# Two tables of places: where 28 mixing steps per tile stand between the steps of a decoder layer's large matmuls

### What is the reference?

```python
h = rms_norm(x, norm_mix_g);  z = h @ w_in                    # 1024 -> 2560 columns
# RWKV-7 half: 8 heads x 64, token shift, decay, delta-rule state, norm, bonus, gate
def step(state, inp):
    r_t, w_t, k_t, v_t, kk_t, a_t = inp
    sa = einsum('bhvk,bhk->bhv', state, -kk_t)
    state = (state * w_t[:, :, None, :] + sa[..., None] * (kk_t * a_t)[:, :, None, :]
             + v_t[..., None] * k_t[:, :, None, :])
    return state, einsum('bhvk,bhk->bhv', state, r_t)
# attention half: 8 query heads, 2 kv heads x 64, window 128, sinks, relative bias
swa_out = swa_sink_attention(zq, zk, zvv, sinks, rel_bias)
x = x + concatenate([rwkv_out, swa_out]) @ w_out
u = rms_norm(x, norm_mlp_g)
x = x + square(relu(u @ w_ff_up)) @ w_ff_down                 # 1024 -> 4096 -> 1024
e = rms_norm(p @ ple_proj, ple_norm_g)
x = x + e * sigmoid(x @ ple_gate)
return rms_norm(x, final_norm_g)
```

### What was edited?

Only the numbers in the two tables change, none of the code that reads them. Both keep 112 entries (4 tiles x 28 steps). Beside the projections most steps move to earlier places, by up to 12; beside `fin` they move by up to 8 in either direction. For the runs of equal numbers: beside the projections, before, steps 1 to 5 of tile 0 share place 6, steps 17 to 20 of tile 2 place 90, steps 1 to 5 of tile 3 place 98, steps 17 to 20 of tile 3 place 114. After, tile 0 has steps 18 to 20 at 28 and 21 to 25 at 29, tile 1 steps 18 to 23 at 56, tile 2 steps 18 to 24 at 85, tile 3 steps 18 to 20 at 113.

```diff
--- before.py
+++ after.py
@@ -180,14 +180,14 @@
 FIN_CHUNKS = 8 + HG * 16 + 2 + 8
 
 
-BESIDE_PROJ = (5, 6, 6, 6, 6, 6, 8, 9, 12, 15, 17, 19, 19, 21, 24, 26, 27, 29, 30, 31, 32, 33, 34, 34, 34, 35, 37, 37, 37, 39, 39,
-               39, 40, 40, 42, 42, 43, 44, 45, 46, 47, 49, 52, 55, 56, 58, 59, 61, 62, 63, 64, 64, 65, 65, 68, 69, 70, 73, 73, 75,
-               76, 76, 79, 79, 80, 81, 83, 84, 85, 86, 87, 88, 89, 90, 90, 90, 90, 91, 92, 92, 93, 93, 95, 97, 97, 98, 98, 98, 98,
-               98, 100, 101, 102, 103, 104, 106, 107, 109, 111, 112, 113, 114, 114, 114, 114, 115, 116, 116, 117, 118, 119, 119)
-BESIDE_FIN = (0, 1, 2, 4, 4, 4, 6, 6, 8, 9, 10, 12, 13, 15, 19, 23, 24, 26, 29, 31, 33, 35, 36, 37, 37, 38, 39, 39, 40, 40, 41, 46,
-               46, 46, 48, 48, 49, 50, 52, 53, 54, 55, 58, 61, 62, 64, 65, 67, 68, 69, 70, 70, 72, 72, 73, 74, 74, 75, 76, 80, 80,
-               80, 82, 82, 84, 85, 87, 91, 95, 97, 100, 102, 103, 104, 105, 106, 107, 108, 109, 109, 110, 110, 112, 113, 113, 114,
-               114, 117, 120, 125, 127, 133, 134, 135, 136, 137, 138, 140, 141, 142, 143, 144, 145, 146, 148, 149, 150, 150, 151,
+BESIDE_PROJ = (3, 5, 5, 5, 6, 7, 9, 11, 13, 14, 15, 17, 19, 20, 22, 24, 26, 27, 28, 28, 28, 29, 29, 29, 29, 29, 31, 31, 31, 34, 34,
+               34, 35, 35, 37, 37, 42, 44, 45, 46, 48, 49, 50, 53, 54, 55, 56, 56, 56, 56, 56, 56, 59, 59, 61, 61, 61, 63, 63, 63,
+               64, 65, 69, 69, 71, 73, 75, 78, 79, 79, 80, 81, 83, 84, 85, 85, 85, 85, 85, 85, 85, 86, 87, 88, 88, 89, 89, 89, 90,
+               92, 94, 95, 96, 99, 100, 102, 104, 106, 107, 109, 111, 112, 113, 113, 113, 114, 115, 115, 115, 117, 119, 119)
+BESIDE_FIN = (0, 1, 2, 4, 4, 4, 6, 6, 10, 12, 13, 16, 18, 22, 23, 25, 28, 29, 30, 31, 32, 33, 34, 34, 35, 38, 38, 40, 40, 40, 44,
+               46, 46, 46, 48, 48, 50, 53, 53, 55, 58, 59, 59, 61, 64, 65, 66, 66, 67, 69, 71, 71, 71, 72, 74, 74, 75, 76, 77, 79,
+               80, 80, 82, 82, 83, 84, 86, 88, 90, 97, 97, 100, 102, 103, 104, 104, 105, 107, 108, 109, 109, 110, 113, 113, 113, 115,
+               116, 117, 120, 123, 125, 125, 128, 133, 134, 136, 137, 138, 141, 143, 144, 145, 146, 147, 148, 149, 150, 150, 151,
                153, 158, 158)
```

### What did one profiled run look like?

The page is one execution under the profiler, slowest core; times in us unless marked ns, Lnnn a source line. Parts: engine busy times, 40 slices in busy tenths (PEclk is TensorE's granted clock), DMA queues, the critical chain, the costliest instruction groups (busy, mean ns, idle before and its releaser), DMA issues.

```text
span 2810.9 us, 57536 instructions
## 1 busy us (share of the span) xinstructions
PE 2748.7 (98%) x25170; PEld 2225.7 (79%) x25170; DVE 1742.8 (62%) x2941; ACT 1110.4 (40%) x1871; POOL 0.2 (0%) x4
## 2 busy tenths in 40 slices
PE   8999999999999999999999999999999999999998
PEld 6877787777878787878787878777888788888876
DVE  5477776757666566685766666857575655444335
ACT  4344443344433342553333424633433344332225
POOL 0000000000000000000000000000000000000000
PEclk9999999999999999999999999999999999999999
DMA  6554544453233233442333233523232234333332
GB/s 197 149 168 113 167 118 132 120 169 109 81 101 101 86 98 96 150 145 87 104 96 98 83 103 128 159 76 110 87 105 84 88 115 157 98 97 97 95 101 75
DMA packets 376197, 319.13 MB, mean 114 GB/s; under 512 B 48747, under 2 KB 328460, under 8 KB 375948
## 3 DMA queue, kind: packets, MB, share of 16 engines
q1 hardware_dynamic: 372272, 312.63, 36.5%
q10 hardware_dynamic: 3676, 2.84, 0.4%
HBM read 277.65 MB, written 38.14 MB: 112 GB/s over the span
## 4 chain that ended last, share of the span: by engine, by line
PE 73%; DVE 3%; ACT 2%; DMA 1%; issue 1%; SPq 0%; ACTq 0%
PE ps L824 13%; PE ps L828 12%; PE ps L827 12%; PE ps L866 9%; PE ps L869 8%; PE ps L870 8%; PE ps L709 1%; DMA wraw_f<-in_w_gate 1%; PE ps L684 1%; PE ps L621 1%; PE ps L765 1%; PE ps L837 1%; PE ps L757 1%; PE ps L627 1%; PE ps L613 1%
## 5 line engine op out<-in xcount | busy, mean ns | idle before, releaser
L1300 DVE TENSOR_TENSOR w_lo<-wraw_f,w_hi 128x1024 fp32r<-128x1024 f32 x408 | 498.0, 1221 | 357.3 <-ACT w_hi L986 356.4
L986 ACT ACTIVATE w_hi<-wraw_f 128x1024 fp32r<-128x1024 f32 x408 | 430.2, 1054 | 624.2 <-PE ps L824 505.9
L824 PE MATMUL ps<-w_hi,h_hi 128*128 128x512 f32 x1280 | 518.4, 405 | 10.8 <-DVE act_lo L1642 10.0
L828 PE MATMUL ps<-w_hi,h_lo 128*128 128x512 f32 x1280 | 501.8, 392 | 0.0
L827 PE MATMUL ps<-w_lo,h_hi 128*128 128x512 f32 x1280 | 501.6, 392 | 0.0
L866 PE MATMUL ps<-act_hi,w_hi 128*128 128x512 f32 x1024 | 408.4, 399 | 1.5 <-DVE w_lo L1300 1.4
L869 PE MATMUL ps<-act_lo,w_hi 128*128 128x512 f32 x1024 | 399.2, 390 | 0.0
L870 PE MATMUL ps<-act_hi,w_lo 128*128 128x512 f32 x1024 | 398.9, 390 | 0.0
L824 PEld LDWEIGHTS ps<-w_hi,h_hi 128*128 128x128 f32 x1280 | 241.7, 189 | 67.8 <-issue 16.9
L828 PEld LDWEIGHTS ps<-w_hi,h_lo 128*128 128x128 f32 x1280 | 241.7, 189 | 53.0
L827 PEld LDWEIGHTS ps<-w_lo,h_hi 128*128 128x128 f32 x1280 | 242.0, 189 | 46.0 <-issue 0.3
(11 more groups left out here) (227 smaller groups left out, 3939.2 us busy)
## 6 DMA issues: line engine op xcount, KB each, us to landing
wraw_f<-in_w_ff_up SPq DMA_DIRECT2D x256, 256.0 KB, 3.3
wraw_f<-in_w_ff_down SPq DMA_DIRECT2D x128, 512.0 KB, 3.8
wraw_f<-in_w_in SPq DMA_DIRECT2D x80, 512.0 KB, 4.4
zT<-tmp SPq DMA_DIRECT2D x80, 256.0 KB, 2.1
wraw_f<-in_w_out SPq DMA_DIRECT2D x32, 512.0 KB, 4.1
wraw_f<-in_w_gate SPq DMA_DIRECT2D x32, 512.0 KB, 4.5
zs<-zT SPq DMA_DIRECT2D x16, 896.0 KB, 6.5
h_lo<-mixT SPq DMA_DIRECT2D x4, 2048.0 KB, 8.0
```

The lines of the kernel that those rows point to most:

```text
L824: mm = T.matmul(ps[:, j, :], ah, wh, start=(first and k == 0), stop=False)
L828: mm = T.matmul(ps[:, j, :], al, wh, start=False, stop=(final and k == 1))
L986: S.activation(w_hi[:, n % 2, :], raw[:, n % 4, :], ACT.Copy).then_inc(w_hi_done, 1)
L1300: V.tensor_tensor(w_lo[:, n % 2, :], raw[:, n % 4, :], w_hi[:, n % 2, :].bitcast(F32), ALU.subtract).then_inc(w_lo_done, 1)
```

### How fast was the old version?

| | |
|---|---|
| median of 3 runs | 2810.95 us (2805.96 to 2812.94) |
| the profiled execution | 2812.94 us, its span 2810.9 us |
| granted TensorE clock, mean | 0.99 |
| TensorE (PE) busy | 2748.7 us, 98% |
| VectorE (DVE) busy | 1742.8 us, 62% |
| ScalarE (ACT) busy | 1110.4 us, 40% |
| chain that ended last | PE 73%, DVE 3%, ACT 2% |

### Faster or slower?

Run time went up by 1.6%.

The kernel after takes 2852.72 us (median of 5 runs, 2852.45 to 2859.31) against 2810.36 us for the kernel before (5 runs); the ratio is 1.0158, 95% interval 1.0143 to 1.0173. The forecast was 2818 us. The profiled execution took 2852.79 us, its span is 2851.0 us against 2810.9 us.

The account below looks back on a forecast made before the run. TensorE was taken to bound the kernel, with only its waits and lowered clock able to move. Tile starts -13, state chains +11 and MLP blocks +9 summed to +7 us, 2818 us, range 2799 to 2834.

Parts of the forecast that it names:

- the price of a shared place beside the MLP blocks: Beside the MLP blocks: dependent steps sharing a place cost +3 us in each of three blocks, +9 us.
- four of the five costly pairs: Beside the MLP blocks: steps 13 and 14, and steps 18 and 19, each on one place for tiles 1 and 2.
- the inverse's round: Steps 13 and 14 beside the MLP blocks: a round of L709 needs three VectorE operations, about 1.4 us by estimate.
- a state link: State chain steps such as 18 and 19, each waiting for a VectorE copy: priced at 0.8 us beside the MLP blocks.
- 1.4 us per block of switching: Beside the MLP blocks: of 4.4 us a block, 1.4 us were spent anyway in switching, leaving +3 us.
- The stretch beside the projections: About 140 to 590 us: -13 us at the starts of tiles 0 and 3, +11 us for stacked state chains.
- the starts of tiles 0 and 3: Beside the projections: unstacking steps 1 to 5 takes back 7 us at tile 0 and 6 us at tile 3, -13.
- the state chains: Steps 18 to 23 beside the projections, stacked: about 11 us of waits, some 8 us of clock, 19 - 8 = +11.
- The strongest way to the other side: Clock stays up in stacked chains, tiles 0 and 3 lose whole dips: -16 + 4 + 3, about 2802 us; faster 0.25.

### Why the forecast of a small loss was wrong in size

**The cause of the measured loss.** In each of the three finishing parts that have mixing beside them, the new table puts dependent steps of a tile on one place, with no filler between them, and TensorE waits there. Steps 13 and 14 of tiles 1 and 2 (two rounds of the triangular inverse) are the worst. Putting only these two shared places into the tables of before made the kernel take 2840.55 us, 31.4 us over before; putting in all five (also steps 18 and 19 of tiles 1 and 2, and step 26 of tile 2 with step 0 of tile 3) made it 2848.03 us, 40.2 us over. Opening the five in the full change, eight entries moved by one place, brought it from 2852.72 to 2819.63 us. Both directions agree, so this is shown and not only argued. A shared place costs only where TensorE has to wait for the step before: in the kernel before, steps 3 to 5 of tiles 0 to 2 share a place beside every finishing part, and mixing waits come to only 0.5 us there between 1300 and 1850 us (0.3 us at L709, 0.2 us at L650).

**The step that failed: the price of a shared place beside the MLP blocks.** The forecast named four of the five costly pairs. It priced the inverse's round at 1.4 us, the time of the three VectorE operations between two rounds, and a state link (steps 18 and 19) at 0.8 us, took off 1.4 us per block of switching, and came to +3 us per block, +9 us in all. Measured between the opening of the first finishing part and the last `inv_row` transposes (L904, once in each finishing part), the three blocks cost 33.7 us. What was missing:

- The wait. A place orders every engine's program, not TensorE's alone. VectorE's step 13 stands behind the filler's own VectorE work of that place. In the kernel with only the two shared places this was `relu` 0.69 us, 1.21 us of waiting for ScalarE, and `h_lo` 0.69 us, and only then the 1.4 us; TensorE waited 3.28 us. In the full change the waits were 3.74 us, behind the logits and a weight conversion, and 2.05 us. This is the main part: between the first and the last `inv_row` TensorE's idle time grew by 32.4 us in the full change.
- The saving. The 1.4 us of switching that the forecast took off per block do not show. The waits at the five shared places sum to 9.8 us in a block, and idle time grew by 11.2, 11.3 and 10.0 us.
- The fifth pair, step 26 of tile 2 with step 0 of tile 3, cost 1.46 us of waiting per block. Step 26 turns the result back through PSUM, VectorE has to read it out (`rw`, L1582, 1.37 us in four operations) and step 0 of the next tile waits for that; with step 0 at the same place nothing covers it. The waits where steps 18 and 19 share a place were 1.73 and 0.79 us.
- The clock, which the forecast had beside the projections and not here. In the full change it is a small part: busy time grew by 2.8 us over the three intervals, as the kernel before had lowered stretches of its own (0.86 between 1635 and 1645 us, 0.83 between 2211 and 2221 us). With only the two shared places put into the tables of before it was 8.9 us for six waits of 3.28 us, 1.5 us each; behind the first of them about 11 large matmuls started 0.43 us apart instead of 0.23 us, behind the others six to eight. The Trainium skill ("TensorE: Matmul & The Clock Gate", Part 1) has a gate with just two levels, 1.2 and 2.4 GHz; the trace agrees, with start distances of 0.43 and 0.23 us.

**The stretch beside the projections: waits about right, the sum not.** The forecast took back 13 us of waits and clock at the starts of tiles 0 and 3, where before steps 1 to 5 share a place, and charged a net 11 us for the state chains (steps 18 to 23) that the new table stacks (11 us of waits and 8 us of clock, less the 8 us of before): -2 us together. Up to the opening of the first finishing part the full change cost 7.8 us, and with this table alone the kernel took 2821.53 us, 12 us over before by its ratio. The starts behaved as said: at tile 0, waits of 4.0 and 1.7 us became 1.06 and 1.24 us and the clock between 150 and 190 us rose from 0.83 to 0.96; at tile 3, the 2.6 us wait at L657 went and the clock between 470 and 510 us rose from 0.91 to 1.00, though 1.22 us at L639 and 1.30 us for a weight conversion came instead. The chains' waits at L757 and L765 sum to 5.5 + 4.3 + 2.0 = 11.8 us, against the forecast's 11 us of waits. What it left out are the tile boundaries: 2.87 and 1.52 us of waiting for `rw` where one such wait of 1.5 us stood before, and 0.78 and 1.46 us at the inverse's rounds against 0.9 us. Idle time in the stretch went from 19.2 to 28.0 us, by 8.8 us. The mean clock stayed at 0.97: what the starts gained, stretches with stacked chains lost (230 to 270 us from 1.00 to 0.91, 310 to 350 us from 1.00 to 0.90). How much each shared place is worth there stays open: with the chains of tiles 1 and 2 and the boundaries opened the kernel took 2817.20 us, only some 4 us less and not clear of noise, and new waits of up to 4.0 us arose at the moved starts.

**The strongest way to the other side did not come about.** The forecast had named a way to 2802 us, by a clock that stays up in the stacked chains. In the full change the clock between 430 and 470 us, where the chain of tile 2 stands, was 0.91, below the 0.96 of before, and it fell in the two stretches just named too.

**A suspicion that was only half right.** Waits of 1.25 and 1.00 us at the transposes of the MLP input (L837) looked like a third cause, from VectorE work of the first tile that had moved in between. With those steps back at their old places these waits shrank to 0.45 and 0.28 us and TensorE's idle time over the three intervals fell by 3.6 us, but the kernel still took 2851.13 us: busy time rose by 4.2 us, with the granted clock at 0.83 instead of 0.91 in the 20 us around the longest wait. One profiled execution of each does not show why.

### What carries over to other kernels?

When a bottleneck engine runs at 98% on fillers between dependent small steps, ask of each dependent pair whether at least one filler stands between them, and check it across the end of one tile and the start of the next too. Price a missing filler by the whole of what stands ahead of the needed operation in the producing engine's own program, its waits for third engines included, and not by the operation alone: here 3.3 us for 1.4 us of work. Then look for a lowered clock behind the wait: here 1.5 us more on average, where it could be read. And when a wait is removed, compare idle time and busy time of the whole stretch: the clock can take back what the wait gave, as it did with the transposes' waits.

### What did the runs show of the hardware?

After a wait of TensorE between two groups of 32x32 matmuls, the matmuls of 128x512 behind them often started 0.43 us apart instead of 0.23 us for a while:

- 3.28 us, six cases (steps 13 and 14 sharing a place in the tables of before): about 11 matmuls once, six to eight in the other five.
- 3.74 us, three cases (full change, tile 1 of each block): nine, five and six.
- 2.05 us, three cases (full change, tile 2 of each block): five in the first block (to 963.3 us), none in the other two.

The waits of 1.73 us (between 64x64 matmuls) and of 1.46 us (between 128x128 and 128x512 matmuls) in the full change were followed by none: the matmuls behind them started 0.23 us apart from the second on. So the same wait between the same instructions was followed by the lower clock in one block and not in two others; what decides it is not shown here.
